# The modulation sums of a two-block transformer kernel: PSUM instead of SBUF, and another engine for a third of the low parts

## The diff under test

Up to the modulation that the feed-forward norm needs, everything is as before. From then on PSUM bank 4 is kept out of the turn of spare banks (three are left), and the modulation accumulator is this bank: 512 columns for one vector, or 256 columns for each of the two vectors of "pair". A row step still loads 512 KB, as two k tiles of 512 columns or four of 256, and does one VectorE instruction for each k tile and vector. After the last row of a chunk ScalarE copies the bank to SBUF and the reduction works from the copy. Chunks are half or a quarter as wide, so there are 4 of g2 with 8 row steps each and 16 of "pair" with 4 row steps each; every chunk ends in three labels (empty, copy, reduce), as every group did before (empty, empty, reduce). Beside that VectorE makes the low part of every third part in the feed-forward; in the last MLP it makes every second one, as before.

```diff
--- before.py
+++ after.py
@@ -109,7 +109,7 @@
     def __init__(self, nc, ctx):
         self.nc, self.ctx = nc, ctx
         self.sems, self.events, self.banks = {}, {}, {}
-        self.counted = False
+        self.late = {}
 
     def sem(self, job):
         if job not in self.sems:
@@ -133,7 +133,7 @@
     def __init__(self, book, e):
         self.book, self.e = book, e
         self.lanes, self.seen = {}, {}
-        self.taken, self.held = 0, [()] * 4
+        self.turn, self.first, self.held = 0, 0, [()] * 4
 
     def lane(self, job, dma=False):
         if job not in self.lanes:
@@ -423,12 +423,17 @@
 
     def take(t, key, *freed_by):
 
-        n = t.engine.taken % len(spare)
-        t.engine.taken += 1
+        n = t.engine.turn
+        t.engine.turn = n + 1 if n + 1 < len(spare) else t.engine.first
         t.wait_ge(*t.engine.held[n])
         t.engine.held[n] = freed_by
         book.banks[key] = n
         return spare[n]
+
+    def keep_bank(t):
+
+        book.late["bank4_freed"] = t.held[0]
+        t.first, t.turn = 1, max(t.turn, 1)
 
     def bank(key):
         return spare[book.banks.get(key, 0)]
@@ -467,7 +472,7 @@
     HALVES = BLOCK_KT // PART_KT
     N_FIRST = 2 * KT
     lo_on_vector = {}
-    made = {"parts": 0, "used": 0, "vector": False}
+    made = {"parts": 0, "used": 0, "vector": 0}
 
     def load_block(y, r):
         slot = r % RAW_SLOTS
@@ -530,7 +535,7 @@
         i = made["parts"]
         if i % HALVES == 0:
             plan.do("load", i // HALVES + N_FIRST)
-        lo_on_vector[i] = made["vector"] and i % 2 == 0
+        lo_on_vector[i] = made["vector"] > 0 and i % made["vector"] == 0
         made["parts"] += 1
         plan.do("split", i)
 
@@ -650,58 +655,77 @@
              "mlp": [("mlp", "norm_mlp_w_2", 8)]}
     cols_of = {"mix": 0, "ffn": 4, "ctx": 2, "attn": 6, "mlp": 8}
     GATES = {"g1": 10, "g2": 11, "ga": 12, "gm": 13}
+
+
+    IN_SBUF = ("g1", "ffn")
     mod_groups, mod_labels, mod_rows = [], ["init"], []
-    acc_user = [None, None]
+    acc_user, last_group = [None, None], {}
     for key, columns in MODS:
         for wname, part, plus_one, vectors in columns:
-            for half in range(D // MOD_COLS):
+            width = MOD_COLS if key in IN_SBUF else NW // len(vectors)
+            per_row = MOD_COLS // width
+            for chunk in range(D // width):
                 g = len(mod_groups)
-                accs = [(half + n) % 2 for n in range(len(vectors))]
-                mod_groups.append((wname, part, plus_one, vectors, half, accs, [acc_user[x] for x in accs]))
-                for n, x in enumerate(accs):
-                    acc_user[x] = f"mod{g}.{n}.sum"
-                c0 = part * D + half * MOD_COLS
-                for k in range(KT):
+                acc = g % 2
+                mod_groups.append((key, wname, part, plus_one, vectors, chunk, width, per_row, acc, acc_user[acc]))
+                acc_user[acc] = f"mod{g}.{len(vectors) - 1}.sum"
+                c0 = part * D + chunk * width
+                for k in range(0, KT, per_row):
                     weight = (ins["w_ada"] if wname == "ada" else ins["w_mod_2"])[0]
-                    mod_rows.append(weight[k * P:(k + 1) * P, c0:c0 + MOD_COLS])
-                    mod_labels.append(f"row{g * KT + k}")
-                mod_labels += ["", "", f"reduce{g}"]
+                    mod_labels.append(f"row{len(mod_rows)}")
+                    mod_rows.append((weight[k * P:(k + per_row) * P, c0:c0 + width], per_row))
+                mod_labels += ["", f"copy{g}" if key not in IN_SBUF else "", f"reduce{g}"]
         mod_labels.append(f"done_{key}")
-        group_of_key = len(mod_groups) - 1
-        last_group = {**(last_group if key != "g1" else {}), key: group_of_key}
+        last_group[key] = len(mod_groups) - 1
+    first_in_psum = last_group[IN_SBUF[-1]] + 1
+    psum_acc = psum[:, 4, :]
 
     def load_mod_row(a, j):
         if j >= len(mod_rows):
             return
         q = a.lane(f"mod_raw{j % MOD_SLOTS}", dma=True)
         q.wait_ge(f"mod.row{j - MOD_SLOTS}" if j >= MOD_SLOTS else None)
-        q.dma(mod_raw[:, j % MOD_SLOTS, :], mod_rows[j]).then_inc(*q(f"mod_raw.{j}", 16))
+        src, n_k = mod_rows[j]
+        q.dma(mod_raw[:, j % MOD_SLOTS, :].rearrange("p (k n) -> p k n", k=n_k), src.rearrange("(k p) n -> p k n", p=P)).then_inc(*q(f"mod_raw.{j}", 16))
 
     def mods_scalar(a):
+        s = a.lane("modulation_copies")
         yield "init"
         for j in range(MOD_SLOTS - 1):
             load_mod_row(a, j)
-        for j in range(1, len(mod_rows)):
-            yield f"row{j}"
-            load_mod_row(a, j + MOD_SLOTS - 2)
+        j = 0
+        for g, (key, _, _, _, _, _, _, per_row, acc, freed) in enumerate(mod_groups):
+            for _ in range(KT // per_row):
+                if j:
+                    yield f"row{j}"
+                    load_mod_row(a, j + MOD_SLOTS - 2)
+                j += 1
+            if key not in IN_SBUF:
+                yield f"copy{g}"
+                s.wait_ge(f"mod.row{j - 1}", freed)
+                s.act(mod_acc[:, acc, 0:NW], psum_acc, ACT.Copy).then_inc(*s(f"mod{g}.copied"))
 
     def mods_vector(d):
         v = d.lane("modulation")
         j = 0
-        for key, columns in MODS:
-            for _ in range(len(columns) * (D // MOD_COLS)):
-                g = j // KT
-                wname, part, plus_one, vectors, half, accs, freed = mod_groups[g]
-                for k in range(KT):
-                    yield f"row{j}"
-                    v.wait_ge(f"mod_raw.{j}", "silu", freed if k == 0 else None)
-                    for (vector, _), x in zip(vectors, accs, strict=True):
-                        m = accumulate(v, mod_acc[:, x, :], mod_raw[:, j % MOD_SLOTS, :], vector, k)
+        for g, (key, wname, part, plus_one, vectors, chunk, width, per_row, acc, freed) in enumerate(mod_groups):
+            for row in range(KT // per_row):
+                yield f"row{j}"
+                v.wait_ge(f"mod_raw.{j}", "silu")
+                if row == 0:
+                    v.wait_ge(freed if key in IN_SBUF else "bank4_freed" if g == first_in_psum else f"mod{g - 1}.copied")
+                slot = mod_raw[:, j % MOD_SLOTS, :].rearrange("p (k n) -> p k n", k=per_row)
+                for kk in range(per_row):
+                    for n, (vector, _) in enumerate(vectors):
+                        sums_here = mod_acc[:, acc, :] if key in IN_SBUF else psum_acc[:, n * width:(n + 1) * width]
+                        m = accumulate(v, sums_here, slot[:, kk, :], vector, row * per_row + kk)
                         m.then_inc(*v(f"mod.row{j}"))
-                    j += 1
-                yield f"reduce{g}"
-                for n, (_, dst) in enumerate(vectors):
-                    reduce_vector(v, f"mod{g}.{n}", mod_cols[:, dst, :], wname, part, half * MOD_COLS // P, MOD_COLS // P, plus_one)
+                j += 1
+            yield f"reduce{g}"
+            for n, (_, dst) in enumerate(vectors):
+                reduce_vector(v, f"mod{g}.{n}", mod_cols[:, dst, :], wname, part, chunk * width // P, width // P, plus_one)
+            if last_group[key] != g:
+                continue
             yield f"done_{key}"
             for name, norm, n in PAIRS.get(key, []):
                 v.tt(mod_cols[:, n + 1, :], mod_cols[:, n + 1, :], col[norm], ALU.mult).then_inc(*v(f"{name}.cols"))
@@ -711,16 +735,18 @@
 
     def mods_tensor(t):
         p = t.lane("modulation_sums")
-        for g, (_, _, _, vectors, _, accs, _) in enumerate(mod_groups):
+        for g, (key, _, _, _, vectors, _, width, _, acc, _) in enumerate(mod_groups):
             yield f"reduce{g}"
-            for n, x in enumerate(accs):
-                reduce_pe(t, "modulation_sums", f"mod{g}.{n}", mod_acc[:, x, :], f"mod.row{g * KT + KT - 1}")
-            for key in GATES:
-                if last_group[key] == g:
-                    yield f"done_{key}"
-                    b = take(p, f"gate.{key}", f"gate.{key}")
-                    p.wait_ge(f"mod{g}.0.cols")
-                    p.transposes(ident, [(b[0:KT, 0:P], mod_cols[:, GATES[key], :])]).then_inc(*p(f"gate.{key}.t"))
+            for n in range(len(vectors)):
+                if key in IN_SBUF:
+                    reduce_pe(t, "modulation_sums", f"mod{g}.{n}", mod_acc[:, acc, :], f"mod.row{(g + 1) * KT - 1}")
+                else:
+                    reduce_pe(t, "modulation_sums", f"mod{g}.{n}", mod_acc[:, acc, n * width:(n + 1) * width], f"mod{g}.copied")
+            if last_group[key] == g and key in GATES:
+                yield f"done_{key}"
+                b = take(p, f"gate.{key}", f"gate.{key}")
+                p.wait_ge(f"mod{g}.0.cols")
+                p.transposes(ident, [(b[0:KT, 0:P], mod_cols[:, GATES[key], :])]).then_inc(*p(f"gate.{key}.t"))
 
     def mods_gpsimd(g):
         for key in GATES:
@@ -1970,6 +1996,8 @@
     plan.do("conv_load")
     plan.need("mods.done_ffn")
```

(8 more changed lines are left out.)

## The computation

```python
def first_block(x, c, ...):
    c_act = jax.nn.silu(c)
    mod = (c_act @ w_ada[l] + b_ada[l])[:, None, :]
    sh1, sc1, g1, sh2, sc2, g2 = jnp.split(mod, 6, axis=-1)
    h = rms_norm(x, norm_mix[l]) * (1.0 + sc1) + sh1
    x = x + g1 * hybrid_mixer(h, ...)
    h = rms_norm(x, norm_ffn[l]) * (1.0 + sc2) + sh2
    x = x + g2 * conv_glu_ffn(h, ...)          # 2048 -> 2 * 5632 -> 2048
    return rms_norm(x, norm_final)

def second_block(x, c, ctx, c_ctx, ...):
    mod = (jax.nn.silu(c) @ w_mod[l] + b_mod[l])[:, None, :]
    sa, ca, ga, sm, cm, gm = jnp.split(mod, 6, axis=-1)
    mod_c = jax.nn.silu(c_ctx) @ w_mod[l] + b_mod[l]
    sa_c, ca_c, ... = jnp.split(mod_c, 6, axis=-1)
    h_c = modulate(x_ctx, norm_attn_w[l], sa_c, ca_c)
    h = modulate(x, norm_attn_w[l], sa, ca)
    ...                                         # attention and pooling on h and h_c
    x = x + ga * mix
    x = x + gm * sq_relu_mlp(modulate(x, norm_mlp_w[l], sm, cm), ...)
    return x
```

## Where the time went without the edit

| what | value |
|---|---|
| time, median of 3 runs | 3543.23 us (3541.31 to 3544.39) |
| profiled execution, its own time | 3547.89 us |
| its span | 3546.1 us |
| TensorE busy | 3003.3 us, 85% of the span |
| VectorE busy | 2019.4 us, 57% |
| GpSimd busy | 2105.0 us, 59% |
| ScalarE busy | 1365.6 us, 39% |
| chain that ended last | TensorE 57%, VectorE 20%, DMA 7%, GpSimd 7%, issue 6%, ScalarE 3% |
| granted TensorE clock, 1500 to 1700 us (feed-forward) | 0.92 |
| granted TensorE clock, 3100 to 3300 us (last MLP) | 1.00 |

### One profiled run, no edit

How to read it: one execution, slowest core, us unless ns; L and a number is a source line. 1 busy time by engine, 2 the same in 40 slices (tenths; PEclk the granted TensorE clock), 3 DMA queues, 4 the chain that set the end, 5 groups by cost and what they waited for, 6 DMA issues and landing times.

```text
span 3546.1 us, 34538 instructions
## 1 busy us (share of the span) xinstructions
PE 3003.3 (85%) x13180; PEld 2392.6 (67%) x13180; DVE 2019.4 (57%) x1931; ACT 1365.6 (39%) x1674; POOL 2105.0 (59%) x812
## 2 busy tenths in 40 slices
PE   0486958977499989988988998777899899999998
PEld 0465847766378767767766786555677688888886
DVE  6455446445655596896877526767554453333334
ACT  1333233333254433433355443343433544444442
POOL 0474323356389787987877996444798544444443
PEclk9998979978699998999998998888999899999999
DMA  8585344366577665665665786544586575555553
GB/s 323 214 275 174 115 135 148 114 237 237 192 244 250 218 217 193 219 220 194 221 215 183 273 276 204 171 152 156 191 314 237 186 267 182 179 189 179 188 191 143
DMA packets 165574, 728.15 MB, mean 205 GB/s; under 512 B 17544, under 2 KB 48976, under 8 KB 104096
## 3 DMA queue, kind: packets, MB, share of 16 engines
q1 hardware_dynamic: 77344, 512.60, 39.8%
q10 hardware_dynamic: 87072, 212.11, 18.2%
q0 software_dynamic: 992, 1.23, 0.2%
HBM read 704.40 MB, written 21.47 MB: 205 GB/s over the span
## 4 chain that ended last, share of the span: by engine, by line
PE 57%; DVE 20%; DMA 7%; POOL 7%; issue 6%; ACT 3%; ACTq 2%; SPq 0%; DVEq 0%; POOLq 0%
PE psum L224 55%; DVE mod_acc L196 7%; POOL w_lo L184 6%; PE psum L236 2%; DMA raw<-w_ada 2%; DVE da_swapped L184 2%; ACTq L240 2%; DVE da_qk L184 1%; DMA mod_raw<-w_ada 1%; DVE first_mod_acc L196 1%; DVE ff_gat L196 1%; DVE rw_prev L184 1%; DVE x_res L184 1%; DVE ff_y L184 1%; DVE rw_mu L184 1%
## 5 line engine op out<-in xcount | busy, mean ns | idle before, releaser
L184 POOL TENSOR_TENSOR w_lo<-raw,w_hi 128x1024 fp32r<-128x1024 f32 (+1 forms) x754 | 2056.7, 2750 | 1181.9 <-ACT w_hi L221 1181.5
L221 ACT ACTIVATE w_hi<-raw 128x1024 fp32r<-128x1024 f32 (+1 forms) x880 | 923.7, 1056 | 1144.2 <-PE psum L224 959.5
L196 DVE SCALAR_TENSOR_TENSOR mod_acc<-mod_raw,vec_cols,mod_acc 128x1024 f32<-128x1024 f32 x360 | 865.3, 2404 | 342.1 <-DMA mod_raw<-w_mod 184.5
L224 PE MATMUL psum<-w_hi,act_a_hi 128*128 128x512 f32 (+1 forms) x2016 | 840.6, 417 | 61.4 <-POOL w_lo L184 46.2
L224 PE MATMUL psum<-w_lo,act_a_hi 128*128 128x512 f32 (+1 forms) x2016 | 815.4, 404 | 0.0
L224 PE MATMUL psum<-w_hi,act_a_lo 128*128 128x512 f32 (+1 forms) x2016 | 814.9, 404 | 0.0
L224 PEld LDWEIGHTS psum<-w_hi,act_a_hi 128*128 128x128 f32 x2016 | 392.5, 195 | 171.7 <-POOL w_lo L184 66.0
L224 PEld LDWEIGHTS psum<-w_hi,act_a_lo 128*128 128x128 f32 x2016 | 391.0, 194 | 94.8
L224 PEld LDWEIGHTS psum<-w_lo,act_a_hi 128*128 128x128 f32 x2016 | 392.7, 195 | 85.8
L184 DVE TENSOR_TENSOR w_lo<-raw,w_hi 128x1024 fp32r<-128x1024 f32 x126 | 154.4, 1226 | 370.0 <-ACT w_hi L221 369.6
L224 PE MATMUL psum<-w_hi,act_b_hi 128*128 128x512 f32 x640 | 269.7, 421 | 5.3 <-POOL w_lo L184 5.3
(11 more groups left out here) (332 smaller groups left out, 2914.5 us busy)
## 6 DMA issues: line engine op xcount, KB each, us to landing
raw<-w_ff SPq DMA_DIRECT2D x128, 1024.0 KB, 4.8
mod_raw<-w_mod ACTq DMA_DIRECT2D x192, 512.0 KB, 4.2
raw<-w_ffn_up SPq DMA_DIRECT2D x88, 1024.0 KB, 4.8
raw<-w_in SPq DMA_DIRECT2D x80, 1024.0 KB, 5.2
mod_raw<-w_ada ACTq DMA_DIRECT2D x128, 512.0 KB, 4.1
raw<-w_ffn_down SPq DMA_DIRECT2D x44, 1024.0 KB, 4.9
raw<-w_ada SPq DMA_DIRECT2D x32, 1024.0 KB, 6.7
raw<-w_in_moba SPq DMA_DIRECT2D x24, 1024.0 KB, 6.4
```

The source lines that it names most:

```text
L184: return NOTHING if self.e is None else self.e.tensor_tensor(o, a, b, op)
L196: return NOTHING if self.e is None else self.e.scalar_tensor_tensor(out=o, in0=a, scalar=s, in1=b, op0=op0, op1=op1)
L221: return NOTHING if self.e is None else self.e.activation(o, a, func, **kw)
L224: return NOTHING if self.e is None else self.e.matmul(o, a, b, start=first, stop=last)
```

## A guess before measuring

In the feed-forward TensorE would be the limit but waits for VectorE. Gains of 60 us there and 10 us in the attention, against steps planned late: 3543 - 70 + 115 = 3588 us, range 3515 to 3640.

## On the chip

The edit cost 1.1% of the run time.

The changed kernel takes 3588.0 us (median of 4 runs, 3579.7 to 3596.2) against 3543.8 us: a ratio of 1.0112, interval 1.0084 to 1.0140. It is 44 us slower. The span of the profiled execution grew by 41.8 us, from 3546.1 to 3587.9 us.

The account below looks back on a forecast made before the run.

Parts of the forecast that it names:

- The flush behind the feed-forward: At the feed-forward's end, TensorE idle: 13 rows x 4.3 + 4 reductions x 4 = 72 us, plus context norm about 18 us.
- The flush before the last MLP: Before the last MLP: its modulation vectors come late by about 8 rows and 2 reductions, 25 us.
- The gain in the feed-forward: In the feed-forward: half of the 120 us lost to TensorE's waits and lowered clock is won, 60 us.
- the clock falls after each wait: Feed-forward matmuls: clock falls after each idle stretch, so g_hi took 448 ns against 406 ns in the up products.
- The low parts on VectorE: In the feed-forward: 88 low parts come back to VectorE at 1.23 us each.
- The relief of VectorE: VectorE's modulation work: shorter row steps, less the returned low parts, relieve it by only some 70 us net.
- A gain of 10 us in the attention: In the attention: 10 us expected to be won, besides what the feed-forward wins.
- The strongest way to the other side: Feed-forward: shorter VectorE steps remove nearly all waits and lowered clock, 130 us; flushes cost 85 us; near 3500 us; faster 0.22.
- a PSUM operand escapes the slowing by GpSimd: VectorE sums in the feed-forward: 255 columns take 0.48 us; a "pair" row step falls from 2 x 3.3 to about 4.2 us.

## Review

### Why the prediction was right

Forecast were 3588 us and slower; measured are 3588.0 us, 44 us slower. The mechanism was the forecast one; that the sum hit the time to the microsecond is luck, since its terms were off by up to 10 us either way. The main cause is the count of plan steps. From the feed-forward on the modulation takes one step every fourth tick, 132 steps in the feed-forward's 528 ticks. g2 and "pair" needed 116 labels before and need 158 now, because their chunks are half or a quarter as wide and each ends in three labels of its own. What does not fit is planned at the end of the stage, where TensorE has nothing else to do. By the profile the stretch from the last sum of the feed-forward's result to the first product of the second block grew by 91.8 us (114.4 to 206.2 us), and the one from there to the norm of the last MLP by 19.7 us. With a step every third tick, so that all fit, and nothing else altered, the kernel took 3515.9 us, 72 us less: by the traces 54 us in the feed-forward and the stretch behind it together (1072.9 to 1019.0 us), and 23 us up to the norm of the last MLP. And empty labels alone, added to the kernel before until it had the new counts, made it slower by 25 us (3568.1 us).

Point by point:

- **The flush behind the feed-forward**, said to cost 13 row steps of 4.3 us, 4 reductions of 4 us and a context norm of 18 us no longer hidden, 90 us: measured 91.8 us. A whole chunk took 20 us there, as reckoned (4 x 4.3 + 4 = 21), with the granted clock at 0.50, the lower of the two levels. But the context norm had not been hidden: before, it ran inside the feed-forward (1821 to 1862 us), and TensorE waited 13.5 us for its rows. Part of the 91.8 us is therefore only moved, and the gain measured in the feed-forward is too large by as much.
- **The flush before the last MLP**, said to be 25 us: measured 20 us (the gap between the second block's last product with its first operand and that norm grew from 8.1 to 27.9 us).
- **The gain in the feed-forward**, said to be 60 us, half of the 120 us lost to waits and the lowered clock: measured 64.9 us, as TensorE's idle time in the stage fell from 89.5 to 61.4 us and the granted clock rose from 0.94 to 0.96. The size was right, but it was a guess at a half, and it is the sum of terms that were not told apart. (That the clock falls after each wait is true of most: of 17 waits over 1.5 us behind the norm, 13 were followed by a fall to the lower of its two levels, 4 were not.) The sums in PSUM are worth 93 us in this stage: with the same chunks in SBUF it took 959.6 instead of 866.7 us. The low parts on VectorE take 28.5 us back: with them on GpSimd the stage took 838.2 us (the whole kernel 3572.2, 16 us less); with a step every third tick they cost 43 us there (902.5 against 859.6 us). And part of the gain is borrowed, as 13 row steps of "pair", 16 of the gate that follows and the context norm left the stage; in the kernel before, empty labels that moved about as much out shortened it by 72 us, and lengthened the stretch behind it by 75 us. With a step every third tick, so that every row step of "pair" and the context norm are inside, with PSUM sums and the low parts on GpSimd it took 859.6 us, 72 us less than before, hardly any of it borrowed (one row step of the gate is missing).
- **The relief of VectorE**, said to be 70 us: its busy time in the stage fell by 121 us (684.8 to 564.1 us). By the forecast's own prices it would have been 88 us (43 for g2 and 154 for "pair", less 108 for the low parts), and it had not taken off the row steps that leave the stage.
- **The low parts on VectorE** were priced at 1.23 us each, as they take in the last MLP. They took 1.59 us here, and the price in busy time was not the whole: VectorE works in order, stands 130 us waiting for ScalarE's high part, and the sums of the feed-forward's result (ff_y), for which TensorE waits, queue behind it.
- **A gain of 10 us in the attention** did not come: of the 19.7 us by which the stretch from the second block's first product to the last MLP's norm grew, the flush is 19.8, so the rest is unchanged.
- **The strongest way to the other side**, nearly all waits removed and cheap flushes, did not happen: TensorE still waited 24 us for ff_y sums and 12 us for low parts on VectorE, and the two flushes lengthened their stretches by 112 us.

That a PSUM operand escapes the slowing by GpSimd was read from the ff_y sum, 1.21 us for 1024 columns in the same stretch where a sum of two SBUF operands took 2.84 us. It held: the sums in PSUM took 476 to 492 ns for 256 columns throughout the feed-forward, and the same chunks in SBUF 833 ns on average. The Trainium skill says the same in "SBUF — State Buffer", section "Who interferes with whom": an instruction of VectorE with two SBUF inputs contends with one of GpSimd that reads SBUF, and one with at most one SBUF input, outside the modes that use two ports, does not. The traces agree, with these numbers.

How the 28.5 us of the low parts divide: TensorE's idle time in the stage grew by 22 us (39.5 to 61.4) and its busy time by 7 us, with the granted clock at 0.96 instead of 0.97. Of the idle time, the waits that name VectorE's low parts and the ff_y sums behind them grew by 19 us and those for GpSimd fell by 7 us; some 9 us of it stay unnamed. What stays open besides: the kernel before was not run with a step every third tick, so what that rate alone is worth with sums in SBUF is not shown.

### What to carry to other kernels

When work is spread over a plan by counted steps, cutting it finer changes the schedule even if it makes the work cheaper: count steps against slots up to each place that needs the result, and change the rate with the grain. Adjusting it here (every third tick instead of every fourth) and leaving the low parts on GpSimd turned a loss of 1.1% into a gain of 2.0% (3469.9 against 3547.4 us in that comparison). An engine off the critical path that has time, as GpSimd had, is not relieved for free: the work lands in another engine's order, in front of what the critical path waits for.

### What the runs showed of the hardware

The slowing by GpSimd is no share of bandwidth but a wait for the end of GpSimd's instruction, and the longest wait hardly depends on the size of the sum. Here are the sums of the feed-forward in three kernels (duration in ns, min/median/max): in SBUF before the change, in SBUF on 8 columns only, and in PSUM after the change:

```profile
L196 DVE SCALAR_TENSOR_TENSOR mod_acc<-mod_raw,vec_cols,mod_acc x164: 1273/3242/3491, 983.2 to 1877.9; 128x1024 f32<-128x1024 f32 x164
```
```profile
L196 DVE SCALAR_TENSOR_TENSOR mod_acc<-mod_raw,vec_cols,mod_acc x163: 214/1453/2470, 981.9 to 1796.0; 128x8 f32<-128x8 f32 x163
```
```profile
L196 DVE SCALAR_TENSOR_TENSOR psum<-mod_raw,vec_cols,psum x365: 476/490/492, 1249.8 to 1805.6; 128x256 f32<-128x256 f32 x183
```

A sum of 8 columns takes 214 ns at least and up to 2470 ns, 2.26 us more, where one low part on GpSimd takes 2413 ns; 1024 columns take 1273 ns at least and up to 3491 ns, 2.22 us more. So cutting the columns in SBUF from 1024 to 8 saved only 1.5 us of 2.8 us on average.

Starts and durations in the traces show whose end it is. Before, 9 of the 165 sums in the feed-forward overlapped no low part of GpSimd, and they took at most 1286 ns; the 156 others took 2896 ns on average. On 8 columns, 48 sums that overlapped none took at most 231 ns, and 117 others 1698 ns on average. In PSUM a sum of 256 columns took 490 ns beside a low part and 489 ns without one. And the slowed sums end at a fixed time after a low part ends, at the median 1.08 us for 1024 columns, 0.28 us for 256 and 0.02 us for 8, each 0.19 us less than the shortest sum of its size. It goes both ways: GpSimd's low part took 2960 ns on average beside the sums in SBUF, and 2407 ns beside the sums in PSUM with all low parts on GpSimd. The Trainium skill states it so in "SBUF — State Buffer", section "Summary: rules for kernel authors": where VectorE's instruction has two SBUF inputs and GpSimd's reads SBUF, the second to be issued is blocked fully until the first is done. The traces agree, with the 1.08, 0.28 and 0.02 us.

This is also part of why the same chunks in SBUF were so slow (3713.3 us): each small instruction can meet a new wait. With a third of the low parts on VectorE in both, 1024 columns waited 0.86 us on average as one instruction (2130 against 1273 ns) and 1.4 us as four of 256 (833 against 485 ns each).
